# Order of the head norms, the taps and the attention steps in the second block's attention

## The diff under test

The order of instructions changes on three engines, in the third attention only; no computation is added or removed. TensorE spreads the inverse root before the half projection. ScalarE makes the head's high part before that of the probabilities. VectorE makes all taps of a step in one place ahead of the scaled tile, and the norm and the low part of the head before it normalises the next probabilities; ahead of the loop it makes four taps instead of three, and the values' low part before the scaled tile 2.

```diff
@@ TensorE, attention
                 for g in range(steps):
                     if g + AHEAD[kind] < steps:
                         scores(kind, g + AHEAD[kind])
+                    if kind == 3 and g and finished(kind, g - 2) is not None:
+                        head_spread(finished(kind, g - 2))
                     late = kind == 2 and g % 4 == 0
                     if piece(kind, g) and not late:
                         t, part, parts = piece(kind, g)
                         project_qk(PROJ[kind], norm, t - 2 if kind == 3 else t, part, parts)
-                    if kind == 3 and g and finished(kind, g - 2) is not None:
-                        head_spread(finished(kind, g - 2))
@@ ScalarE, attention
                     if kind == 3 and begun is not None:
                         head_square(begun)
-                    prob_high(kind, g)
                     if kind == 3 and halfway is not None:
                         head_high(halfway)
+                    prob_high(kind, g)
@@ VectorE, attention
                         head_inverse(halfway)
                     if g + AHEAD[kind] < steps:
                         maxima(kind, g + AHEAD[kind])
-                    if kind == 3 and begun is not None:
-                        head_scaled(begun)
                     if kind == 3:
-                        taps(1)
+                        taps(TAPS_A_STEP[g % 4])
                     if kind == 2 and begun is not None:
                         rope(PROJ[kind], begun, place_of(kind, begun)[0])
                     if kind < 3 and halfway is not None:
                         q_low(*place_of(kind, halfway))
+                    if kind == 3 and begun is not None:
+                        head_scaled(begun)
+                    if kind == 3 and halfway is not None:
+                        if g:
+                            head_norm(halfway)
+                        head_low(halfway)
                     if kind == 1:
                         for h in OLOW.get(g, ()):
                             normed_low(h)
@@
                     if kind == 1 and begun is not None:
                         rope_add(begun)
-                    if kind == 3:
-                        taps(TAPS_A_STEP[g % 4] - 1)
-                        if g and halfway is not None:
-                            head_norm(halfway)
                     prob_low(kind, g)
-                    if kind == 3 and halfway is not None:
-                        head_low(halfway)
@@ VectorE, ahead of attention(3)
             for t in range(2):
                 head_low(t)
-            taps(3)
+            taps(4)
+            values_low("v3", (0,), T)
             head_scaled(2)
-            values_low("v3", (0,), T)
             head_inverse(2)
             attention(3)
```

## The program it belongs to

```python
def rmsnorm(x, g):
    inv = lax.rsqrt(jnp.mean(xf * xf, axis=-1, keepdims=True) + EPS)
    return (xf * inv).astype(x.dtype) * g

# forgetting_attention: q and k are normed per head
qh, kh, vh = heads(q, g_q), heads(k, g_k), heads(v, None)
s = einsum("bhqd,bhkd->bhqk", qi, kh) * scale + ci[..., :, None] - c[:, :, None, :]
p = softmax(where(k_pos <= q_pos, s, -inf))
out = einsum("bhqk,bhkd->bhqd", p, vh)

# conformer_conv_branch
a = a_in[..., :CONV_CH] * sigmoid(a_in[..., CONV_CH:])
a = causal_depthwise_conv(a, w_dw, b_dw)      # 31 taps
```

## Where the time went without the edit

| | |
|---|---|
| time, median of 3 | 2118.33 us (2117.39 to 2119.2) |
| the profiled execution | 2117.39 us |
| its span | 2115.6 us |
| TensorE (PE) busy | 2048.3 us, 97% |
| VectorE (DVE) busy | 1226.4 us, 58% |
| ScalarE (ACT) busy | 942.5 us, 45% |
| the chain that ended last | PE 85%, DVE 10%, issue 3%, ACT 2% |

### One profiled run, no edit

The page is one execution under the profiler, slowest core; times in us unless marked ns, Lnnn a source line. Parts: engine busy times, 40 slices in busy tenths (PEclk is TensorE's granted clock), DMA queues, the critical chain, the costliest instruction groups (busy, mean ns, idle before and its releaser), DMA issues.

```text
span 2115.6 us, 28726 instructions
## 1 busy us (share of the span) xinstructions
PE 2048.3 (97%) x9976; PEld 1687.2 (80%) x9976; DVE 1226.4 (58%) x1842; ACT 942.5 (45%) x1494; POOL 901.2 (43%) x660
## 2 busy tenths in 40 slices
PE   6999999999999989899999999999999999999999
PEld 5778778888887867778888888778878788888887
DVE  7487857546265768856726356548779473213222
ACT  5455645434244556644524334544652544323222
POOL 4322125545455431034555555434115454454454
PEclk9999999999999989999999999999999999999999
DMA  4322122332233210012223323222103223233223
GB/s 148 99 75 75 51 70 95 104 100 97 92 100 110 80 61 31 31 52 98 99 100 99 99 91 109 90 90 82 49 21 101 89 90 100 90 100 99 97 92 110
DMA packets 52612, 183.21 MB, mean 87 GB/s; under 512 B 6432, under 2 KB 6688, under 8 KB 52512
## 3 DMA queue, kind: packets, MB, share of 16 engines
q1 hardware_dynamic: 51072, 177.76, 25.7%
q10 hardware_dynamic: 1440, 4.07, 0.5%
HBM read 176.04 MB, written 2.10 MB: 84 GB/s over the span
## 4 chain that ended last, share of the span: by engine, by line
PE 85%; DVE 10%; issue 3%; ACT 2%; DMA 0%; SPq 0%; DVEq 0%; ACTq 0%
PE PS L530 84%; DVE acc L1588 2%; PE PS L753 1%; DVE nmax L1707 1%; DVE ptlo L1759 1%; ACT Bhi L1089 1%; DVE Blo L1581 1%; DVE AR L1751 1%; DVE X L1624 0%; DVE nmax L1718 0%; DVE nmax L1710 0%; DVE qklo L1697 0%; DVE AR L2223 0%; DMA X<-in_xT 0%; DVE Blo L2227 0%
## 5 line engine op out<-in xcount | busy, mean ns | idle before, releaser
L522 POOL TENSOR_TENSOR wlo<-raw,whi 128x512 fp32r<-128x512 f32 x656 | 901.0, 1396 | 1203.3 <-ACT whi L1068 1201.7
L530 PE MATMUL PS<-Bhi,whi 128*128 128x512 f32 x2368 | 936.7, 396 | 33.2 <-POOL wlo L522 15.0
L530 PE MATMUL PS<-Blo,whi 128*128 128x512 f32 x2368 | 925.7, 391 | 0.0
L530 PE MATMUL PS<-Bhi,wlo 128*128 128x512 f32 x2368 | 925.5, 391 | 0.0
L1068 ACT ACTIVATE whi<-raw 128x1024 fp32r<-128x1024 f32 x328 | 345.4, 1056 | 529.5 <-PE PS L530 429.1
L530 PEld LDWEIGHTS PS<-Bhi,whi 128*128 128x128 f32 x2368 | 446.9, 189 | 142.3 <-issue 30.9
L530 PEld LDWEIGHTS PS<-Bhi,wlo 128*128 128x128 f32 x2368 | 446.8, 189 | 94.5
L530 PEld LDWEIGHTS PS<-Blo,whi 128*128 128x128 f32 x2368 | 447.1, 189 | 90.3 <-issue 0.5
L1572 DVE TENSOR_TENSOR AR<-PS,R 128x512 f32<-128x512 f32 x170 | 115.2, 689 | 236.3 <-PE PS L530 224.7
L1624 DVE TENSOR_TENSOR X<-X,PS 128x512 f32<-128x512 f32 x88 | 60.4, 687 | 230.7 <-PE PS L530 230.1
L1869 DVE SCALAR_TENSOR_TENSOR AR<-AR,par_sb 128x511 f32<-128x511 f32 x88 | 117.5, 1335 | 8.8 <-ACT AR L1295 8.8
(11 more groups left out here) (230 smaller groups left out, 2035.5 us busy)
## 6 DMA issues: line engine op xcount, KB each, us to landing
raw<-in_weights SPq DMA_DIRECT2D x328, 512.0 KB, 3.2
AR<-AR SPq DMA_DIRECT2D x56, 64.0 KB, 2.0
X<-in_xT ACTq DMA_DIRECT2D x4, 512.0 KB, 7.7
out<-X SPq DMA_DIRECT2D x8, 256.0 KB, 3.7
AR<-in_pT ACTq DMA_DIRECT2D x2, 512.0 KB, 3.4
par_sb<-in_parameters ACTq DMA_DIRECT2D x1, 322.0 KB, 4.6
AR<-in_positions ACTq DMA_DIRECT2D x1, 256.0 KB, 8.9
con_sb<-in_constants ACTq DMA_DIRECT2D x1, 198.5 KB, 8.8
```

What stands on the lines that cost most here:

```text
L522: ins = pool.tensor_tensor(wlo[:, j, c], raw[:, j % RAWS, c], f32(whi[:, j, c]), ALU.subtract)
L530: return pe.matmul(out, w, x, start=start, stop=stop)
```

## Expected

TensorE does not idle from 1498 to 1536 us, so waits put there are paid in full; 2.7 + 3.5 + 3.0 - 1.4 = +7.8 us, taken as 7 for overlap, gives 2125.3 us, range 2116 to 2133.

## Measured

Slower: a run takes 0.7% more time than it did.

| | before | after |
|---|---|---|
| time, median | 2118.76 us (2117.39 to 2121.55, 4 runs) | 2134.1 us (2131.96 to 2136.03, 4 runs) |
| ratio | | 1.007 (95% interval 1.0053 to 1.0088) |
| the profiled execution, span | 2115.6 us | 2132.9 us |
| PE, DVE, ACT busy | 2048.3, 1226.4, 942.5 us | 2057.4, 1227.8, 942.5 us |

The change makes the kernel 15.3 us slower. The work is the same; TensorE is busy 9 us longer, so it is not idle time alone.

What follows compares the result with a forecast made beforehand.

Steps and rivals of the forecast that it cites:

- The wait ahead of the loop: Ahead of the loop, VectorE makes scaled tile 2 later, so TensorE waits about 2.7 us for its square.
- The spread ahead of the half projection: In steps 1, 3, 5 and 7 TensorE waits for the reciprocal the half projection hid: together 3.5 us.
- The late squares: In even steps the scaled tile comes behind one to three taps: 1 us each for steps 2, 6, 8, together 3.
- Given back: TensorE's 0.42 us wait for the bank head_norm frees, and perhaps 1 us of waits for ptlo, go: 1.4 us less.

## Looking back

### Why the prediction was wrong

It forecast slower, 2125.3 us with a range to 2133; measured were 2134.1 us. The direction was right and so were most of the places; the size was too small by more than half (+7 us against +15.3), because one term was missing.

**The main cause.** VectorE makes the scaled tile of each head behind the taps (and, ahead of the loop, behind the values' low part as well). The square, the sums, the root and the spread hang on that tile, so TensorE, which had no slack there, waits for the square; and behind some of these waits it runs at half clock for a few microseconds (a granted clock of 0.53 in the 7 us behind the first). With the tile put back ahead of the taps in the loop the kernel took 2125.0 us, with the old order ahead of the loop 2128.8 us, and with both 2119.0 us, a ratio of 1.0 (0.999 to 1.0009) to the kernel before. How the loss of 15.3 us splits is an estimate from one profiled execution of each kernel: 7.6 us of new idle time of TensorE and 8.6 us of lower granted clock, together 16.2, while this stretch grew by 16.3 us in these executions. The other parts of the change together cost nothing that shows in the time.

**The step that failed: the sum held idle time alone.** The prediction added 2.7 + 3.5 + 3.0 - 1.4 = 7.8 us of waits. The idle time of TensorE did grow by 7.6 us (5.6 to 13.2 us between 1475 and 1600 us), though that agreement is partly luck, as the terms below were off both ways. But the granted clock there cost 12.0 us instead of 3.4, another 8.6 us, and the prediction gave that no term. The profile before had the warning: in the one stretch where TensorE waited much, 1540 to 1560 us, it idled 3.87 us and the clock stood at 0.83, which is 3.4 us more, 1.88 times the idle time in all. The same factor on the new waits would have given 7.8 x 1.88 = 14.7 us, an estimate made in hindsight: from 1475 to 1500 us TensorE idled 1.14 us with the clock at 1.00, so the factor is not fixed. The page "TensorE: Matmul & The Clock Gate" of the Trainium skill, section "HAM oscillation — how this bites in real kernels", tells of a kernel whose matmuls run at the lower clock after each wait for data, and takes the penalty as half the throttled time. An estimate by that rule puts the 7 us at 0.53 behind the first wait at 3.3 us, and the trace comes near it: with that wait filled by matmuls of no use, clock 1.00, the same work took 2.8 us less. What did not follow was the total: filling one or both long waits gave 2132.1 and 2129.8 us, with intervals that overlap that of the change, and with the first wait alone filled the slow clock behind a later one lasted longer. So how much of the 8.6 us could be had back stays open.

**The wait ahead of the loop: right.** TensorE was to wait 2.7 us for the square of tile 2, whose scaled tile comes behind four taps and the values' low part; measured 2.61.

**The spread ahead of the half projection: right in kind, too large.** TensorE was to wait there for the reciprocal. Forecast 1.0, 0.9, 0.7 and 0.9 us in steps 1, 3, 5 and 7. In the changed kernel the waits are 0.63, 0.70, 0.51 and 0.70, 2.5 us. Alone, on the kernel before, this part cost 2.4 us of waits there, and 3.75 us of time (ratio 1.0019, 1.001 to 1.0028). The forecast also left out that two waits for the reciprocal of the kernel before would shrink: 0.72 us ahead of the loop became 0.39, and 0.94 us in step 9 went, 1.3 us together. With the wait ahead of the loop filled, and the clock at 1.00 there, the 0.72 us were back; why the two shrink was not tested. With the scaled tile ahead of the taps, and the head's norm and both its parts early, its cost cannot be seen. Which of those other moves gives it back was not tried.

**The late squares: too small, and in part in other steps.** TensorE was to wait for the square of each tile scaled behind the taps. An estimate of 1 us each for steps 2, 6 and 8; measured are 0.88 in step 0, none in step 2, 0.35 in step 4, 0.27 in step 6 and 2.45 in step 8, 3.95 us. A tap was taken as 0.7 us. That is its time while GpSimd rests. Steps 4 and 8 have three taps each, and GpSimd splits weights at the same time; POOL and DVE of the changed kernel:
```profile
1551.05 2.99 POOL L522 TENSOR_TENSOR wlo<-raw,whi 128x512 fp32r<-128x512 f32 x2 [13.30 <-ACT whi L1068]
```
```profile
1521.44 3.81 DVE L2091 SCALAR_TENSOR_TENSOR AR<-AR,par_sb 128x512 f32<-128x512 f32 x3
...
1551.44 3.81 DVE L2091 SCALAR_TENSOR_TENSOR AR<-AR,par_sb 128x512 f32<-128x512 f32 x3
...
1560.50 2.07 DVE L2091 SCALAR_TENSOR_TENSOR AR<-AR,par_sb 128x512 f32<-128x512 f32 x3
```
Three taps take 3.81 us beside GpSimd and 2.07 us alone. Both inputs of such a tap lie in SBUF. "SBUF — State Buffer" of the Trainium skill, section "Who interferes with whom", says that a VectorE instruction with two SBUF inputs contends with a GpSimd instruction that reads SBUF; these rows agree with it. Before, the scaled tile stood ahead of that. GpSimd alone does not explain step 8, though: the taps of step 4, at 1521.44 us, took the same 3.81 us, and TensorE waited 0.35 us there:
```profile
1526.56 1.05 PE L530 MATMUL PS<-con_sb,sq 128*128 128x2 f32 x8 [0.35 <-ACT sq L1461]
```
Both squares come equally late, 5.1 us behind the start of the taps. What differs is TensorE's own work: in step 4 a half projection (2.9 us) stands before the sums, and step 8 is the first step without one. The forecast put 1 us at step 8 and nothing at steps 0 and 4.

**Given back: 0.1 us of 1.4.** The wait for the bank that `head_norm` frees (0.42 us) went, as forecast. The waits of TensorE for the low part of the probabilities, of which 1 us was to go, did not shrink, they went from 3.4 to 3.7 us in total: the one in step 11 fell from 2.12 to 0.28 us, the one in step 10 rose from 0.81 to 2.89 us, as `head_norm` and `head_low` now stand before the low part of step 9 on VectorE and its high part waits behind `head_high` on ScalarE.

### What to carry to other kernels

Where a tile must pass four engines before the busiest one can use it, its first link goes ahead of all filler work (here the taps): put back there, it was worth 9 us in the loop and 5 to 6 us ahead of it. Removing a wait from an engine with slack (VectorE's 1.48 us) gained nothing here, while the waits that came on the saturated engine were paid in full and with a slower clock on top. How long such a wait is depends also on what work of its own the saturated engine has before it: the same delay cost 0.35 us behind a half projection and 2.45 us without one. When a forecast adds idle time to TensorE, read from the same profile what the granted clock did behind earlier waits and add that term; in this kernel it was about as large as the waits.

### What the runs showed of the hardware

Short waits can bring the half clock too, but not each of them does. In the changed kernel the clock stood at 1.00 from 1490 to 1499 us, behind a wait of 0.39 us, and at 0.57 from 1499 to 1503 us, behind one of 0.88 us that ended at 1496.63 and one of 0.63 us that ended at 1499.39; behind 0.70 us in step 3, the only wait for 10 us, the matmuls of the projection ran at full clock, and behind 0.27 us in step 6 and 0.70 us in step 7 the granted clock of the next 4 us was 0.61:
```profile
1490.00:1499.00 9.00, 7.76 (x62) 6.46 (x62) 6.75 (x19) 5.98 (x15) 2.25 (x2) 1.00 0.19 60
1499.00:1503.00 4.00, 3.61 (x20) 2.98 (x21) 3.77 (x8) 2.77 (x7) 0.00 (x0) 0.57 0.00 0
1543.00:1547.00 4.00, 4.00 (x23) 3.18 (x22) 2.81 (x7) 2.39 (x6) 0.00 (x0) 0.61 0.00 0
```
Two waits close together are not enough either: behind 0.35 us in step 4 and 0.51 us in step 5 the clock stayed at 1.00. Nor does one wait always cost the same: behind the first long wait (2.6 us) the granted clock from 1482 to 1489 us was 0.53 in the changed kernel, and 0.76 in the one with the scaled tile ahead of the taps in the loop, whose work up to there is the same. The loss also differs from execution to execution of one kernel: with two waits filled the times span 8 us, at mean clocks of 0.984 to 0.989. What decides whether a short wait brings it was not tested and stays open.
